# Where the low halves of the next head's weights are made, and when the first tile's columns are taken

**Profile.** The page is one execution under the profiler, slowest core; times in us unless marked ns, Lnnn a source line. Parts: engine busy times, 40 slices in busy tenths (PEclk is TensorE's granted clock), DMA queues, the critical chain, the costliest instruction groups (busy, mean ns, idle before and its releaser), DMA issues.

```text
span 1519.5 us, 26587 instructions
## 1 busy us (share of the span) xinstructions
PE 1480.6 (97%) x8212; PEld 1253.4 (82%) x8212; DVE 886.8 (58%) x2588; ACT 988.6 (65%) x2721; POOL 687.2 (45%) x1775
## 2 busy tenths in 40 slices
PE   7999999999999999999999999999999999999997
PEld 6788888877888888878888888778888888888886
DVE  6766667675555556575455566754555566732332
ACT  7888888786666666776666666866666767611211
POOL 5665554466454443575544443665544335500000
PEclk9999999999999999999999999999999999999999
DMA  7543333141432222214322222124322221243332
GB/s 288 189 152 127 126 126 123 62 176 50 158 129 70 70 71 66 62 48 162 130 70 70 71 70 66 65 64 144 129 71 70 70 67 41 84 156 134 124 124 69
DMA packets 75713, 157.32 MB, mean 104 GB/s; under 512 B 8576, under 2 KB 45824, under 8 KB 66880
## 3 DMA queue, kind: packets, MB, share of 16 engines
q1 hardware_dynamic: 75584, 155.75, 29.8%
HBM read 111.16 MB, written 44.56 MB: 102 GB/s over the span
## 4 chain that ended last, share of the span: by engine, by line
PE 83%; DVE 8%; ACT 3%; issue 3%; POOL 1%; SPq 1%; DMA 0%; DVEq 0%; POOLq 0%; ACTq 0%
PE pab L563 39%; PE qkb L685 8%; PE oar L635 8%; PE qkb L750 6%; PE pab L750 6%; PE qkb L592 4%; PE tb L626 4%; DVE scores L1167 2%; DVE masked L1098 1%; DVE kq L1197 1%; PE qkb L588 1%; PE oar L608 1%; PE oar L607 1%; PE oar L605 1%; PE tb L737 1%
## 5 line engine op out<-in xcount | busy, mean ns | idle before, releaser
L563 PE MATMUL pab<-w_hi,xr 128*128 128x512 f32 x2176 | 780.9, 402 | 0.5 <-POOL w_lo L1324 0.4
L563 PEld LDWEIGHTS pab<-w_hi,xr 128*128 128x128 f32 x2176 | 410.9, 189 | 80.5 <-ACT w_hi L806 0.9
L563 PE MATMUL pab<-w_lo,xr 128*128 128x512 f32 x1088 | 425.7, 391 | 0.0
L1391 POOL TENSOR_TENSOR dd<-dd 128x64 f32<-128x64 f32 x340 | 106.3, 313 | 505.1 <-DVE dd L1150 505.1
L563 PEld LDWEIGHTS pab<-w_lo,xr 128*128 128x128 f32 x1088 | 206.0, 189 | 33.3
L1118 DVE TENSOR_TENSOR q<-tb,q 64x128 fp32r<-64x128 f32 x136 | 39.3, 289 | 286.7 <-ACT kp L893 285.7
L685 PE MATMUL qkb<-kp,q 128*128 128x512 f32 (+3 forms) x656 | 186.1, 365 | 7.5 <-DVE mxs L1167 5.8
L913 ACT ACTIVATE scores<-scores,nmx 128x128 f32<-128x128 f32 (+16 forms) x136 | 156.6, 1160 | 13.7 <-DVE nmx L1177 13.7
L685 PEld LDWEIGHTS qkb<-kp,q 128*128 128x128 f32 x656 | 118.5, 188 | 48.0 <-issue 15.4
L635 PE MATMUL oar<-vv,at 128*128 128x128 f32 x1104 | 152.4, 277 | 0.0
L853 ACT ACTIVATE fb<-pab,nrs 128x256 f32<-128x256 f32 x68 | 32.3, 475 | 180.1 <-PE pab L563 180.1
(11 more groups left out here) (158 smaller groups left out, 2721.6 us busy)
## 6 DMA issues: line engine op xcount, KB each, us to landing
xr<-xs SPq DMA_DIRECT2D x51, 1024.0 KB, 5.3
xs<-xr SPq DMA_DIRECT2D x17, 1024.0 KB, 3.9
w_raw<-in_w_heads SPq DMA_DIRECT2D x48, 256.0 KB, 6.1
w_raw<-in_x_turned SPq DMA_DIRECT2D x17, 512.0 KB, 4.5
mix<-mx SPq DMA_DIRECT2D x68, 128.0 KB, 2.2
xr<-mix SPq DMA_DIRECT2D x17, 512.0 KB, 5.1
w_raw<-in_x_prompt SPq DMA_DIRECT2D x16, 512.0 KB, 3.9
scores<-in_x_prompt SPq DMA_DIRECT2D x16, 512.0 KB, 4.5
```

What stands on the lines that cost most here:

```text
L563: last = mm(pab[:, b, :], x, w[:, kt, 512 * b:512 * b + 512], start=(kt == 0 and part == 0 and w is w_hi), stop=(kt == KT - 1 and part == 1))
L1391: g.tensor_tensor(o[:, :, 0, :], ref, c[:, :, 0, :], sub)
```

**Starting point.**

| | before |
|---|---|
| median of 3 runs | 1521.24 us (1520.01 to 1522.27) |
| profiled execution | 1521.33 us, span 1519.5 us |
| TensorE matmul busy | 1480.6 us, 97% of the span |
| VectorE / ScalarE / GpSimd busy | 886.8 / 988.6 / 687.2 us |
| granted TensorE clock, mean | 0.996 |

**Task.**

```python
xn = rmsnorm(x, norm_g)
qa, ka, va, za, qr, fr, ir, zr = split(xn @ w_in)      # 8 blocks of 128 columns for each head
dist = abs(q_pos[:, None] - k_pos[None, :])
scores = q @ k.T * SCALE - slope[h] * dist             # two maps for each head
scores = where(visible_by_chunk, scores, -inf)
a = softmax(scores[0]) - lam * softmax(scores[1])
oa = a @ v
orec, state = gated_recurrence(qr, fr, ir, state_h)    # decays by exp of cumulated log gates
y = rmsnorm(x + concat(rmsnorm(oa) * silu(za), rmsnorm(orec) * silu(zr)) @ w_out, final_g)
```

**Change tried.** At the end of each head (tile SAMPLE) the low parts of the halves b = 1, eight pieces of 128x512, move from GpSimd to VectorE: three before the cumulated decay, five behind it. Of the halves b = 0, GpSimd takes the pieces 0 to 3 ahead of its `exponents` and piece 4 behind `apply_decay`; VectorE keeps 5 to 7. The bias table is made at the beginning of the program, with one operation for each of its halves where there were a cast and an operation over both; the raw weights that lay in its place lie in `w_raw`. In the first tile ScalarE takes the attention's columns before it does `copy_recurrence` and the two `x_square`, and GpSimd does `x_scale(1)` behind `exponents`.

```diff
--- before.py
+++ after.py
@@ -82,8 +82,11 @@
 def lo_of(h, b, kt):
 
     if h > 0:
-        name = "w_lo_pool" if b else "w_lo_vec"
-        return name, LO_FIRST[name] + (h - 1) * KT + kt + 1
+        if b:
+            return "w_lo_vec", LO_FIRST["w_lo_vec"] + (h - 1) * LO_VEC + kt + 1
+        if kt < LO_LATE:
+            return "w_lo_pool", LO_FIRST["w_lo_pool"] + (h - 1) * LO_LATE + kt + 1
+        return "w_lo_vec", LO_FIRST["w_lo_vec"] + (h - 1) * LO_VEC + KT + kt - LO_LATE + 1
     ahead = 0 if b else 1
     if kt in LO_POOL:
         return "w_lo_pool", ahead * len(LO_POOL) + LO_POOL.index(kt) + 1
@@ -100,6 +103,8 @@
 QK_USES = 2 * NCH + 2 * NT
 XRING = 3
 LO_POOL = (2, 6)
+LO_LATE = 5
+LO_VEC = 2 * KT - LO_LATE
 LO_FIRST = dict(w_lo_vec=2 * (KT - len(LO_POOL)), w_lo_pool=2 * len(LO_POOL))
 EVEN, ODD = (NT + 1) // 2, NT // 2
 PAIRS = PT // 2
@@ -167,7 +172,7 @@
 
         w_raw0 = ([scores[:, m, 1024 * a:1024 * a + 1024] for m in range(2) for a in range(2)]
                   + [vv[:, 8 * a:8 * a + 8, :].rearrange("p k c -> p (k c)") for a in range(2)]
-                  + [bias[:, 1024 * a:1024 * a + 1024] for a in range(2)])
+                  + [w_raw[:, a, :] for a in range(2)])
 
         w_halves = w_raw[:, :, :].rearrange("p s (a c) -> p (s a) c", a=2)
 
@@ -185,7 +190,7 @@
         ones = sb("ones", [P, P])
         gains2 = sb("gains2", [P, 2, P])
 
-        tables = (at[:, :, :].rearrange("p a c -> p (a c)").bitcast(i32), scores[:, 1, 1024:2048].bitcast(i32))
+        tables = (at[:, :, :].rearrange("p a c -> p (a c)").bitcast(i32), xx[:, 0:KT, :].rearrange("p a c -> p (a c)").bitcast(i32))
         lamv = masked[:, 0:2 * P].rearrange("p (a d) -> p a d", a=4)
         lbr = sb("lbr", [P, 2, HEADS])
         lbw = sb("lbw", [P, 4, HEADS])
@@ -392,7 +397,11 @@
 
                 def raw_ahead(b, kt):
 
-                    if not first:
+                    if first and kt == 0:
+                        for name in ("w_lo_vec", "w_lo_pool"):
+                            sp.wait_ge(S[name], LO_FIRST[name])
+                            apart(sp)
+                    elif not first:
                         name, n = lo_of(h, b, kt)
                         sp.wait_ge(S[name], n)
                         apart(sp)
@@ -930,12 +939,12 @@
                     recurrence_columns(h, t)
                     if first and t == 0:
                         x_high(1)
-                        x_square(1)
+                        attention_columns(h, t, lambda c: None)
                     if t == SAMPLE:
                         split_weights(h, 1, (6, 7))
                     if before:
                         softmax_exp(*before)
-                    if first and t + 2 < NT:
+                    if first and 0 < t < NT - 2:
                         x_square(t + 2)
                     if t == SAMPLE and h == HEADS - 1:
                         first_hi(0)
@@ -947,7 +956,11 @@
                     if t == SAMPLE:
                         split_weights(h, 0, (0, 1))
                     chunks = len(chunks_of(before[1])) if before else 0
-                    attention_columns(h, t, lambda c: copy_weights(*before, (c,)) if c < chunks else None)
+                    if first and t == 0:
+                        x_square(1)
+                        x_square(2)
+                    else:
+                        attention_columns(h, t, lambda c: copy_weights(*before, (c,)) if c < chunks else None)
                     if t == SAMPLE:
                         for c in range(4):
                             if c >= 2:
@@ -1035,6 +1048,11 @@
             for m in range(2):
                 rows = slice(HD - HD * m, P - HD * m)
                 tt(q2[rows, m, 1, :], ones[rows, :], ones[rows, :], ALU.subtract)
+            for part in range(2):
+                dve.wait_ge(S["table_ready"], part + 1)
+                last = stt(bias[:, 1024 * part:1024 * part + 1024], tables[part], -1.0, tables[part], ALU.mult, ALU.min)
+            setup_link(last)
+            setup_link(v.memset(bias[0:CHUNK, SEQ - CHUNK:SEQ], MASKED))
             dve.wait_ge(S["gains_in"], 16)
             x_low(0)
             split_weights(-1, 1, (0, 1, 3, 4, 5, 7))
@@ -1065,16 +1083,6 @@
                 chain[0] += 1
                 ins.then_inc(S["vec_chain"], 1)
                 need(dve, h, "vec_chain", chain[0])
-
-            def make_bias():
-
-                dve.wait_ge(S["w_lo_pool"], LO_FIRST["w_lo_pool"])
-                for part in range(2):
-                    dve.wait_ge(S["table_ready"], part + 1)
-                    last = v.tensor_copy(bias[:, 1024 * part:1024 * part + 1024], tables[part])
-                setup_link(last)
-                setup_link(stt(bias[:, :], bias[:, :], -1.0, bias[:, :], ALU.mult, ALU.min))
-                setup_link(v.memset(bias[0:CHUNK, SEQ - CHUNK:SEQ], MASKED))
 
             def head_start(h):
                 if not (isinstance(h, int) and h == 0):
@@ -1211,17 +1219,15 @@
                     if t == SAMPLE and h == HEADS - 1:
                         first_lo(0)
                     if t == SAMPLE:
-                        split_weights(h, 0, (0, 1))
+                        split_weights(h, 1, (0, 1, 2))
                     accumulate_decay(h, t)
                     if t == SAMPLE:
-                        split_weights(h, 0, (2, 3, 4))
-                    if first and t == 0:
-                        make_bias()
+                        split_weights(h, 1, (3, 4, 5, 6, 7))
                     if t == SAMPLE and h == HEADS - 1:
                         first_lo(1)
                     split_qk(h, t)
                     if t == SAMPLE:
-                        split_weights(h, 0, (5, 6, 7))
+                        split_weights(h, 0, range(LO_LATE, KT))
                     biased_scores(h, t, before)
                     if first and t + 2 < NT:
                         x_low(t + 2)
@@ -1298,6 +1304,9 @@
             setup_link(g.memset(causal[:, :], 1.0))
             g.affine_select(out=ident[:, :], in_=ident[:, :], compare_op=ALU.not_equal, fill=1.0, base=0,
                             pattern=[[-1, P]], channel_multiplier=1).then_inc(S["masks_ready"], 1)
+            for part in range(2):
+                g.iota(tables[part], pattern=[[-2, 1024]], base=2 * (SEQ - P - 1024 * part),
+                       channel_multiplier=2).then_inc(S["table_ready"], 1)
             def x_scale(t):
 
                 pool.wait_ge(S["x_sq"], t + 1)
@@ -1339,13 +1348,6 @@
             split_weights(-1, 1, LO_POOL)
             x_scale(0)
             split_weights(-1, 0, LO_POOL)
-
-            name, n = lo_of(0, 0, 3)
-            pool.wait_ge(S[name], n)
-            for part in range(2):
-                g.iota(tables[part], pattern=[[-2, 1024]], base=2 * (SEQ - P - 1024 * part),
-                       channel_multiplier=2).then_inc(S["table_ready"], 1)
-
 
             chain = [0]
 
@@ -1401,14 +1403,16 @@
                 chain[0] = 0 if first else -2
                 for t in range(NT):
                     before = (h, t - 1) if t > 0 else None if first else (h - 1, SAMPLE)
+                    if t == SAMPLE:
+                        split_weights(h, 0, range(LO_LATE - 1))
+                    exponents(h, t)
                     if first and t == 0:
                         x_scale(1)
-                    if t == SAMPLE:
-                        split_weights(h, 1, range(KT))
-                    exponents(h, t)
                     if before:
                         head_scales(*before, h)
                     apply_decay(h, t)
+                    if t == SAMPLE:
+                        split_weights(h, 0, (LO_LATE - 1,))
                     gates(h, t)
                     if first and t + 2 < NT:
                         x_scale(t + 2)
```

**Effect.** Run time went up by 0.78%.

The changed kernel takes 1532.75 us, median of 4 runs (1531.64 to 1533.77), beside 1521.06 us for the kernel before in the same comparison: ratio 1.0078, 95% interval 1.0066 to 1.0089. It is 11.7 us slower. The profiled execution has a span of 1531.9 us (before 1519.5), TensorE matmuls busy 1485.9 us (1480.6), a mean granted clock of 0.993 (0.996).

The account below looks back on a forecast made before the run. TensorE was taken to bound the kernel, through its idle time at four head ends and in the first tile: 1521.2 - 5.2 (head ends) - 3.3 (first tile) = 1512.7 us, range 1507.5 to 1518.5 us.

Parts of the forecast that it names:

- the relief at the head ends: Four head ends: with GpSimd quiet beside VectorE's last maxima and masked scores, TensorE waits 2.2 us a head less.
- the charge of 0.9 us a head: Head ends: cost set against the gain, for GpSimd's `kq` products hardly moving and piece 4 holding up the gates.
- a net gain of 1.3 us: Head ends: 2.2 us a head gained less 0.9 us charged, about 5 us in four heads.
- the other side: Head ends: GpSimd's pieces slow VectorE's combination, delaying exponents some 4 us each; about 1526 us, slower given chance 0.04.
- the first tile: Program's first tile: earlier attention columns and unslowed exponents start the products at about 37.1 us, 3.3 us gained despite waiting for q.

**Why the prediction was wrong.**

**The main cause.** VectorE and GpSimd slowed each other, and the change put more of their work side by side. At each head end GpSimd's four pieces of `w_lo` run beside VectorE's combination of the scores and the first three of the eight pieces that VectorE took over; they hold VectorE up by 4.2 us a head. VectorE's other five pieces run beside GpSimd's exponents, which so take 6.2 us instead of 5.0. The split of the keys comes late, and TensorE waits 2.87 us for it; the cumulated decay, the exponents and GpSimd's `kq` products behind them come late too, and TensorE takes these products 3.6 to 3.8 us later in each of the first three heads, counted from the products of the head before (in the first head, of the second tile). With GpSimd's four pieces left out the kernel took 1521.3 us instead of 1532.75; with the head ends put back it took 1517.4 us. So 11.4 of the 15.4 us that the new head ends cost hang on these four pieces. With VectorE's first three pieces left out as well, so that its other five are nearly done when the exponents run, it took 1512.8 us.

**Right: the relief at the head ends.** The forecast was 2.2 us a head, because GpSimd is quiet while VectorE works on the last tile's maxima and masked scores. TensorE's wait for the maxima fell from 0.99 to 0.17 us and that for the combined scores from 1.53 us to nothing in the first head, 2.35 us; the two additions on `masked` took 0.49 instead of 1.86 us. Over the whole kernel the two waits fell by 8.4 us, where 8.8 us was forecast.

**Wrong: the charge of 0.9 us a head.** The step that failed was the price against that relief. It supposed that GpSimd's `kq` products hardly move and that TensorE comes to them about 2 us earlier, and it charged 0.9 us for that and for one more piece ahead of the gates. By its own terms this was too little: in the kernel before, TensorE had waited 0.17 us for these products already, so with the products unmoved it would have waited out the whole relief. And they moved. In the second head, which both kernels entered at 347.5 us, they ended 3.8 us later than before: the exponents began 2.7 us later, the rest came in and behind them. In the first head they ended at 347.46 us, where they had ended at 347.41, and the forecast seems to hold; but TensorE was 3.6 us ahead there from the first tile, so this is two shifts that cancel, and no support for it. From mark to mark a head costs 2.9 to 3.8 us more than before, where a net gain of 1.3 us was forecast. The reason given, that GpSimd waits for the high parts of b = 0, was not what held the exponents either: GpSimd's four pieces ended at 334.23 us, and it then stood 1.56 us for VectorE's cumulated decay.

What was not priced at all in this step was VectorE. Eight pieces went to it and five away, three more in all, and they stand ahead of the split of q and k, where five had stood. At undisturbed times that would just have fitted (with GpSimd's pieces out VectorE even waited 0.21 us for ScalarE); with GpSimd's pieces beside them it did not, by 3.4 us.

**Partly seen: the other side.** The strongest way to a slower kernel was named as GpSimd's pieces slowing VectorE's combination and delaying the exponents, with 1526 us. This is the mechanism that came, but slower was given a chance of 0.04, and its price left out that the slowing also hits the pieces behind the combination and by them the split of the keys, and, in the last head, where the second low part of the first output operand stands behind all eight pieces, a wait of 4.7 us instead of 0.3 and, behind it, 2.0 us lost at half speed. The profile before already held the evidence: the same pairing of the two engines was the gain that the forecast counted.

**The rule behind it.** The delay went with GpSimd's pieces and not with their place: with GpSimd's pieces moved behind the combination, 4.79 us fell to 2.74, and 3.46 us grew to 7.49. The Trainium skill, "SBUF — State Buffer", section "SBUF: two separate sides", states that VectorE and GpSimd share a pair of ports by an exclusive lock for a whole instruction, and that a VectorE operation with two inputs in SBUF takes part in it against a GpSimd operation that reads SBUF. The traces agree: the combination, the pieces, the decay (0.41 to 1.50 us) and GpSimd's exponents (0.29 to 0.74 us) have two such inputs and wait for one another, while the operation on the maxima, one input of which is in PSUM, took 0.74 to 0.75 us beside GpSimd's eight pieces in the kernel before and without them in the changed one.

**Half speed hid behind a later wait.** After the 2.87 us wait the matmuls of heads 1 and 2 took 0.63 instead of 0.39 us for 3 to 4 us, at a granted clock of 0.50 and 0.52 (the level of 1.2 GHz); in head 3 the granted clock was 1.00 there. Timelines of TensorE in the changed kernel, heads 2 and 3:

```profile
666.67 0.71 PE L694 MATMUL qkb<-kp,q 128*128 128x192 f32 x2 [2.87 <-issue]
673.30 0.46 PE L597 MATMUL qkb<-kq 128*128 128x128 f32 x2 [0.99 <-issue]
...
992.43 0.44 PE L694 MATMUL qkb<-kp,q 128*128 128x192 f32 x2 [2.87 <-issue]
...
999.06 0.46 PE L597 MATMUL qkb<-kq 128*128 128x128 f32 x2 [2.50 <-POOL kq L1372]
```

Both need 6.63 us from one mark to the next: where the clock was full the wait for GpSimd was longer by as much. So the lower clock cost nothing there, and nor did the wait at the keys by itself; the products set the time.

**Right: the first tile.** 3.3 us were forecast from TensorE's earlier columns and the undisturbed exponents, with a new wait of about 2.6 us for q. The new wait was 2.52 us, the products were taken at 36.89 us (forecast 37.1), and with the head ends put back the kernel took 1517.4 us, 3.8 us less than before. GpSimd had the products ready at 36.44 us and did not hold TensorE; TensorE came 0.45 us later from its own projection, which the wait for q had held. In the kernel before, TensorE had run at a granted clock of 0.50 from 29.8 to 35.0 us behind its 4.14 us wait, and still stood 0.62 us for the products, so that half speed cost nothing either. The bias table fitted into VectorE's idle time: its two operations ended at 6.2 us, and the split of the first x began at 6.43 instead of 6.39 us.

**What to carry to other kernels.**

Where two engines hold each other up, moving work from one to the other does not take the delay away; it moves to what then runs beside it. So before such a move, list what the other engine does in the new stretch, with disturbed durations, and follow every result that it makes there to the engine that sets the end. A gain in time of arrival is worth only as much as the next mark on the way moves too: TensorE had taken GpSimd's products 0.17 us after it came to them, so coming 2 us earlier could gain nothing until they came earlier too. And compare such a mark from one mark to the next, not by the clock: here the products of the first head ended at 347.4 us before and after, which hid that every head had become 2.9 to 3.8 us longer.

**What the runs showed of the hardware.**

That the delay is conserved to about a tenth was not expected: four GpSimd operations of 128x512 cost VectorE 4.2 us beside the combination and three pieces, 4.2 us beside the combination, the decay and five pieces, and 4.0 to 4.4 us beside five pieces alone. Nor that a pairing slows small operations so much: 128x64 on GpSimd went from 0.29 to 0.74 us beside VectorE's 128x512 of 0.69 us, as if each waited for one whole operation of the other, while VectorE's were hardly slower (five in 3.46 us, against 3.07 us when only the last of them lay beside these small ones).

The clock after a wait of the same length differed from launch to launch. Behind a wait of 2.5 us for q in the first tile the scores' matmuls took 0.41 us in the changed kernel (granted clock 1.00), and 0.66 us in the profiled launches of the one with the head ends put back and of the one with GpSimd's pieces behind the combination (0.51 and 0.50, the level of 1.2 GHz); the products then came at 36.89, 38.18 and 40.03 us. In three other launches (with GpSimd's pieces left out, with VectorE's first three left out as well, and with the decay ahead of all eight pieces) the granted clock was 0.50 already behind the wait of 1.4 us before it; the wait for q was then 0.9 us instead of 2.5, and the products were taken at 36.45 to 36.90 us all the same. The first of these effects goes with the spread of the kernel with the head ends put back (seven launches at 1517.1 to 1517.7 us, three at 1519.9 to 1520.3; the profiled one is among the three), but only one launch of each was profiled, so that link is open.
